# A three-pass fp32 transformer kernel: start from PSUM, diagonals before the weight split, last merge and output projection in halves, last norm's sum on VectorE

### What is the reference?

```python
# block 1, first layer
xn = rms_norm(h, norm_g)
q, k, v, f_logit, o_gate = split(xn @ w_in)

# block 2: every sublayer is h + resid_w * gate * rms_norm(fn(u)), u = rms_norm(h) * (1 + scale) + shift
def token_mixer(u, ...):
    qa, ka, va, qd, kd, vd, ga, gd = split(u @ w_in)
    ya = stick_breaking_attention(qa, ka, va)            # 8 heads of 64
    yd = differential_attention(qd, kd, vd, lam)         # 4 heads, (softmax1 - lam * softmax2) V
    yd = rms_norm(yd, subln) * (1.0 - lambda_init)
    merged = sigmoid(ga) * (ya @ w_branch_sb) + sigmoid(gd) * (yd @ w_branch_da)
    return merged @ w_out

def swiglu(u, w_gate, w_up, w_down):
    return (silu(u @ w_gate) * (u @ w_up)) @ w_down
```

### Which lines change?

At the start the first unit's load is cut into two halves with their own semaphores, ScalarE and VectorE form the high and low parts of the first tiles from PSUM, the copies to `h` follow in pairs, mostly behind the first weights, and the transposition of the vectors moves behind the first unit. In the token mixer, the diagonals of heads 2 and 3 are made before the weight split that they followed. The merge's second half is worked on in quarters, the splits of the output projection's first unit move ahead of the first half's high and low parts, and that unit runs its first four k steps for both output tiles before the last four. In `outer_pair`, which three stages use, the wait for the second unit's second half moves from the first unit's k loop to the second unit's, and the norm's sum stands before the last k step. The last late norm's squares are summed on VectorE and then by one product.

```diff
@@ -403,9 +403,16 @@
 
             def stream(name):
                 for seg in GEMMS[name]["segs"]:
-                    with sp.Fori(0, seg[1][5]) as it:
+                    with sp.Fori(int(seg[0] == 0), seg[1][5]) as it:
                         load_pair(GEMMS[name], seg, it)
 
+            sp.wait_ge(lo_ready, 1)
+            for n in range(2):
+                kts = slice(n * KD // 2, (n + 1) * KD // 2)
+                sp.dma_start(raw[0][:, n * UNIT // 2:(n + 1) * UNIT // 2].rearrange("p (k m) -> p k m", m=UNIT_W),
+                             fox_w[:, kts, 0:UNIT_W]).then_inc(raw_landed[0] if n else w_half_landed, 16)
+            sp.wait_ge(lo_ready, 2)
+            sp.dma_start(raw[1][:, 0:UNIT].rearrange("p (k m) -> p k m", m=UNIT_W), fox_w[:, :, UNIT_W:2 * UNIT_W]).then_inc(raw_landed[1], 16)
             for name in order[:-1]:
...
@@ -550,21 +557,24 @@
 
 
             def first_tiles_hi(g):
-                act.wait_ge(h_ready, 2 * g + 2)
+                act.wait_ge(h_turned, 2 * g + 2)
                 for k in range(2 * g, 2 * g + 2):
-                    ins = nc.scalar.activation(x_hi[:, k, :], h[:, k, :], ACT.Copy, scale=first_gain[:, k:k + 1])
+                    ins = nc.scalar.activation(x_hi[:, k, :], ps[:, k, 0:L], ACT.Copy, scale=first_gain[:, k:k + 1])
                 ins.then_inc(x_hi_ready, 1)
 
             act.wait_ge(gain_ready, 1)
-            for g in range(3):
-                first_tiles_hi(g)
+            first_tiles_hi(0)
+            first_tiles_hi(1)
+            act.wait_ge(w_half_landed, 16)
+            nc.scalar.activation(w_hi[0][:, 0:UNIT // 2], raw[0][:, 0:UNIT // 2], ACT.Copy).then_inc(half_hi, 1)
+            first_tiles_hi(2)
+            first_tiles_hi(3)
             act.wait_ge(raw_landed[0], 16)
-            nc.scalar.activation(w_hi[0][:, 0:UNIT // 2], raw[0][:, 0:UNIT // 2], ACT.Copy).then_inc(half_hi, 1)
-            first_tiles_hi(3)
             nc.scalar.activation(w_hi[0][:, UNIT // 2:UNIT], raw[0][:, UNIT // 2:UNIT], ACT.Copy).then_inc(hi_ready, 1)
             split_hi(0, 1, UNIT)
             act.wait_ge(const_set, 1)
             for g in range(4):
+                act.wait_ge(h_ready, g + 1)
                 nc.scalar.activation(sq[:, 2 * g:2 * g + 2, :], h[:, 2 * g:2 * g + 2], ACT.Square).then_inc(norm_sq, 1)
             inverse_rms(0, L)
             act.wait_ge(vec_ready, 1)
...
@@ -923,9 +933,10 @@
                 tiles = proj2[:, 24 + 8 * s + 4 * it:28 + 8 * s + 4 * it, :]
                 nc.scalar.activation(tiles, tiles, ACT.Sigmoid).then_inc(gates_ready, 1)
 
-            def merge(it):
-                act.wait_ge(merge_lo, it * 2 + 2)
-                nc.scalar.activation(g_hi[:, 4 * it:4 * it + 4, 0:SEQ], merged[0], ACT.Copy).then_inc(merge_hi, 1)
+            def merge(added, tiles):
+                act.wait_ge(merge_lo, added)
+                k = slice(tiles.start % 4, tiles.start % 4 + tiles.stop - tiles.start)
+                nc.scalar.activation(g_hi[:, tiles, 0:SEQ], merged[0][:, k], ACT.Copy).then_inc(merge_hi, 1)
 
             v_out()
             da_exps(0)
@@ -978,10 +989,11 @@
             sigmoids(1, 1)
             sigmoids(1, 0)
             act.preload_act_table_set(LN_EXP)
-            merge(0)
             split_hi(mix_out, 0, UNIT)
-            merge(1)
+            merge(2, slice(0, 4))
             split_hi(mix_out, 1, UNIT)
+            merge(4, slice(4, 6))
+            merge(5, slice(6, 8))
             gemm("mix_out", tile_squares(2), defer=True)
             first_half_hi("glu2_up")
             inverse_rms(7, SEQ)
...
@@ -1239,28 +1251,29 @@
             V.tensor_copy(first_gain, ps[:, 7, L:L + KD]).then_inc(gain_ready, 1)
             dve.wait_ge(gain_ready, 1)
 
-            def first_tile_lo(k):
-                dve.wait_ge(x_hi_ready, k // 2 + 1)
-                ins = V.scalar_tensor_tensor(out=x_lo[:, k, :], in0=h[:, k, :], scalar=first_gain[:, k:k + 1], in1=x_hi[:, k, :].bitcast(F32),
-                                             op0=ALU.mult, op1=ALU.subtract)
-                if k % 2:
-                    ins.then_inc(x_lo_ready, 1)
-
-            for k in range(KD):
-                dve.wait_ge(h_turned, k + 1)
-                V.tensor_copy(h[:, k, :], ps[:, k, 0:L]).then_inc(h_ready, 1)
-                if k == 2:
-                    dve.wait_ge(h_ready, 2)
-                if k >= 2:
-                    first_tile_lo(k - 2)
+            def first_tiles_lo(g):
+                dve.wait_ge(x_hi_ready, g + 1)
+                for k in range(2 * g, 2 * g + 2):
+                    ins = V.scalar_tensor_tensor(out=x_lo[:, k, :], in0=ps[:, k, 0:L], scalar=first_gain[:, k:k + 1], in1=x_hi[:, k, :].bitcast(F32),
+                                                 op0=ALU.mult, op1=ALU.subtract)
+                ins.then_inc(x_lo_ready, 1)
+
+            def first_tiles_out(g):
+                V.tensor_copy(h[:, 2 * g:2 * g + 2, :], ps[:, 2 * g:2 * g + 2, 0:L]).then_inc(h_ready, 1)
+
+            first_tiles_lo(0)
+            first_tiles_out(0)
+            first_tiles_lo(1)
             dve.wait_ge(half_hi, 1)
             V.tensor_tensor(w_lo[0][:, 0:UNIT // 2], raw[0][:, 0:UNIT // 2], w_hi[0][:, 0:UNIT // 2].bitcast(F32), ALU.subtract).then_inc(half_lo, 1)
-            dve.wait_ge(h_ready, KD)
-            first_tile_lo(KD - 2)
-            first_tile_lo(KD - 1)
+            first_tiles_lo(2)
+            first_tiles_lo(3)
             dve.wait_ge(hi_ready, 1)
             V.tensor_tensor(w_lo[0][:, UNIT // 2:UNIT], raw[0][:, UNIT // 2:UNIT], w_hi[0][:, UNIT // 2:UNIT].bitcast(F32), ALU.subtract).then_inc(lo_ready, 1)
+            for g in range(1, 4):
+                first_tiles_out(g)
             split_lo(0, 1, UNIT)
+            sum_squares(0, L)
             dve.wait_ge(vec_turned, 1)
             V.tensor_copy(cols[:, 0, 0:VEC_ROWS[0]], ps[:, VEC_AT[0][0], 0:VEC_ROWS[0]]).then_inc(vec_ready, 1)
             dve.wait_ge(vec_ready, 1)
...
@@ -1892,13 +1904,13 @@
             da_lo(1)
             sb_lo(0)
             da_row_max(2)
+            da_diagonals(2)
             gate_split(3)
             sb_cap(1)
-            da_diagonals(2)
             sb_fail(1)
             da_row_max(3)
+            da_diagonals(3)
             gate_split(4)
-            da_diagonals(3)
             da_scale(2)
             gate_split(5)
             da_lo(2)
...
@@ -1915,37 +1927,53 @@
             sb_lo(3)
             split_lo(branch + 1, 0, UNIT)
 
+            def gate_tiles(it, s, t):
+                at = 24 + 8 * (1 - s) + 4 * it
+                return V.tensor_tensor(merged[s][:, t], proj2[:, at + t.start:at + t.stop, :],
+                                       ps[:, 2 * s + t.start // 2:2 * s + t.stop // 2, :].rearrange("p a (b c) -> p (a b) c", c=SEQ), ALU.mult)
+
             def gated_branch(it, s):
                 read_wait(branch + it, s)
                 dve.wait_ge(gates_ready, 2 * it + s + 1)
                 if s == 0:
                     dve.wait_ge(merge_lo, it * 2 + 1)
-                at = 24 + 8 * (1 - s) + 4 * it
-                V.tensor_tensor(merged[s], proj2[:, at:at + 4, :],
-                                ps[:, 2 * s:2 * s + 2, :].rearrange("p a (b c) -> p (a b) c", c=SEQ), ALU.mult).then_inc(banks_free[s], 1)
-
-            def merge(it):
-                for s in range(2):
-                    dve.wait_ge(banks_free[s], branch + it + 2)
-                V.tensor_tensor(merged[0], merged[0], merged[1], ALU.add).then_inc(merge_lo, 1)
-                dve.wait_ge(merge_hi, it + 1)
-                V.tensor_tensor(g_lo[:, 4 * it:4 * it + 4, 0:SEQ], merged[0], g_hi[:, 4 * it:4 * it + 4, 0:SEQ].bitcast(F32),
-                                ALU.subtract).then_inc(merge_lo, 1)
+                gate_tiles(it, s, slice(0, 4)).then_inc(banks_free[s], 1)
+
+            def add_merged(t):
+                V.tensor_tensor(merged[0][:, t], merged[0][:, t], merged[1][:, t], ALU.add).then_inc(merge_lo, 1)
+
+            def merged_lo(converted, tiles):
+                k = slice(tiles.start % 4, tiles.start % 4 + tiles.stop - tiles.start)
+                dve.wait_ge(merge_hi, converted)
+                V.tensor_tensor(g_lo[:, tiles, 0:SEQ], merged[0][:, k], g_hi[:, tiles, 0:SEQ].bitcast(F32), ALU.subtract).then_inc(merge_lo, 1)
 
             gated_branch(0, 0)
             split_lo(branch + 1, 1, UNIT)
             gated_branch(0, 1)
-            merge(0)
+            for s in range(2):
+                dve.wait_ge(banks_free[s], branch + 2)
+            add_merged(slice(0, 4))
+            split_lo(mix_out, 0, UNIT)
+            merged_lo(1, slice(0, 4))
             gated_branch(1, 0)
-            split_lo(mix_out, 0, UNIT)
-            gated_branch(1, 1)
-            merge(1)
+            read_wait(branch + 1, 1)
+            dve.wait_ge(gates_ready, 4)
+            steps.done(gate_tiles(1, 1, slice(0, 2)))
+            steps.wait()
+            dve.wait_ge(banks_free[0], branch + 3)
```

(61 more changed lines are left out.)

### What did one profiled run look like?

How to read it: one execution, slowest core, us unless ns; L and a number is a source line. 1 busy time by engine, 2 the same in 40 slices (tenths; PEclk the granted TensorE clock), 3 DMA queues, 4 the chain that set the end, 5 groups by cost and what they waited for, 6 DMA issues and landing times.

```text
span 1424.9 us, 28580 instructions
## 1 busy us (share of the span) xinstructions
PE 1356.0 (95%) x11399; PEld 1305.3 (92%) x11399; DVE 978.7 (69%) x1349; ACT 620.2 (44%) x693; POOL 72.0 (5%) x103
## 2 busy tenths in 40 slices
PE   7999999999999998999999899998999898899998
PEld 6998799999999887999999899997999798899986
DVE  5765578887667764888866777866775456796644
ACT  4255454434253344544433444433335463544443
POOL 3000000000001000000000011110010000000000
PEclk9999999999999999999999999999999999999999
DMA  6641155557756323555677588985484244475553
GB/s 203 207 147 60 60 181 174 187 185 203 221 173 185 118 93 116 180 192 189 198 193 221 185 268 270 276 241 176 151 273 133 89 148 148 146 238 177 179 175 119
DMA packets 243787, 252.16 MB, mean 177 GB/s; under 512 B 4793, under 2 KB 228284, under 8 KB 243716
## 3 DMA queue, kind: packets, MB, share of 16 engines
q1 hardware_dynamic: 232448, 211.96, 47.5%
q0 software_dynamic: 11072, 39.14, 8.1%
q10 hardware_dynamic: 196, 0.06, 0.0%
HBM read 250.08 MB, written 1.05 MB: 176 GB/s over the span
## 4 chain that ended last, share of the span: by engine, by line
PE 79%; DVE 9%; ACT 6%; issue 4%; DMA 1%; DVEq 0%; ACTq 0%; SPq 0%
PE ps L2086 63%; PE ps L2695 4%; ACT w_hi L437 3%; DVE w_lo L1042 2%; PE ps L2110 2%; PE ps L2297 1%; PE ps L2308 1%; DVE proj L1062 1%; PE ps L2164 1%; DMA raw<-in_ffn_w_down 1%; PE ps L2054 1%; PE ps L2232 1%; PE ps L2564 1%; PE ps L2259 0%; PE ps L2479 0%
## 5 line engine op out<-in xcount | busy, mean ns | idle before, releaser
L2086 PE MATMUL ps<-x_hi,w_hi 128*128 128x272 f32 (+2 forms) x2080 | 601.5, 289 | 12.0 <-DVE x_lo L1210 4.2
L1042 DVE TENSOR_TENSOR w_lo<-raw,w_hi 128x2048 fp32r<-128x2048 f32 (+1 forms) x187 | 447.8, 2395 | 222.3 <-ACT w_hi L437 221.5
L2086 PE MATMUL ps<-x_lo,w_hi 128*128 128x272 f32 (+2 forms) x2080 | 594.5, 286 | 0.0
L2086 PE MATMUL ps<-x_hi,w_lo 128*128 128x272 f32 (+2 forms) x2080 | 593.8, 285 | 0.0
L437 ACT ACTIVATE w_hi<-raw 128x2048 fp32r<-128x2048 f32 (+1 forms) x187 | 373.2, 1996 | 418.4 <-PE ps L2086 356.7
L2086 PEld LDWEIGHTS ps<-x_hi,w_hi 128*128 128x128 f32 x2080 | 395.3, 190 | 16.0 <-issue 13.7
L2086 PEld LDWEIGHTS ps<-x_hi,w_lo 128*128 128x128 f32 x2080 | 395.6, 190 | 0.0
L2086 PEld LDWEIGHTS ps<-x_lo,w_hi 128*128 128x128 f32 x2080 | 395.3, 190 | 0.3
L2086 PE MATMUL ps<-g_hi,w_hi 128*128 128x256 f32 (+2 forms) x592 | 169.7, 287 | 8.3 <-DVE g_lo L1932 3.0
L2086 PE MATMUL ps<-g_hi,w_lo 128*128 128x256 f32 (+2 forms) x592 | 168.5, 285 | 0.0
L2086 PE MATMUL ps<-g_lo,w_hi 128*128 128x256 f32 (+2 forms) x592 | 168.0, 284 | 0.0
(11 more groups left out here) (358 smaller groups left out, 1451.6 us busy)
## 6 DMA issues: line engine op xcount, KB each, us to landing
raw<-in_ffn_w_gate SPq DMA_DIRECT2D x44, 1024.0 KB, 5.1
raw<-in_ffn_w_up SPq DMA_DIRECT2D x44, 1024.0 KB, 5.2
v_tok<-in_w_ada POOLq DMA_DIRECT2D x72, 512.0 KB, 4.4
raw<-in_ffn_w_down SPq DMA_DIRECT2D x24, 1408.0 KB, 7.1
raw<-in_w_in SPq DMA_DIRECT2D x20, 1024.0 KB, 5.2
raw<-in_fox_w_in SPq DMA_DIRECT2D x16, 1024.0 KB, 5.6
raw<-in_hgrn_w_in SPq DMA_DIRECT2D x16, 1024.0 KB, 5.5
raw<-in_ffn_w_down SPq DMA_DIRECT2D x11, 1024.0 KB, 4.9
```

What stands on the lines that cost most here:

```text
L1042: V.tensor_tensor(w_lo[s][:, 0:size], raw[s][:, 0:size], w_hi[s][:, 0:size].bitcast(F32), ALU.subtract).then_inc(lo_ready, 1)
L2086: ins = T_.matmul(dst, w[:, kt, m * P:(m + 1) * P], x[:, kt, 0:T], start=(kt == 0 and i == 0), stop=(kt == kts - 1 and i == 2))
```

### What were the times without the change?

| | |
|---|---|
| Time, median of 3 (lowest to highest) | 1423.92 us (1422.11 to 1427.04) |
| Profiled execution, time / span | 1426.6 us / 1424.9 us |
| TensorE matmul / weight load busy | 1356.0 us (95%) / 1305.3 us (92%) |
| VectorE / ScalarE / GpSimd busy | 978.7 us (69%) / 620.2 us (44%) / 72.0 us (5%) |
| Chain that ended last | TensorE 79%, VectorE 9%, ScalarE 6%, issue 4%, DMA 1% |
| HBM read | 250.08 MB, 176 GB/s over the span |

### Did it help?

The edit saved 1.4% of the run time.

| | before | after |
|---|---|---|
| Time, median (lowest to highest) | 1423.01 us (1422.05 to 1427.04) | 1403.91 us (1402.71 to 1404.29) |
| Span of the profiled execution | 1424.9 us | 1401.0 us |
| TensorE matmul busy | 1356.0 us | 1341.5 us |
| VectorE / ScalarE busy | 978.7 / 620.2 us | 981.4 / 620.0 us |
| Granted clock, mean | 0.982 | 0.991 |

The medians differ by 19.1 us. The ratio, formed from the executions and not from the medians, is 0.9859 (95% interval 0.9841 to 0.9877), a gain of 17.5 to 22.6 us. Of all executions in this document one, of the kernel with the new start alone, took 5145 us, and it is left out of that kernel's ratio.

What follows compares the result with a forecast made beforehand. TensorE, busy for 95% of the span, was taken to set the end. Gains at four places summed to 11 to 18 us, taken as 13 because removed waits partly return: 1411 us, 8 in 10 between 1406 and 1416.5.

Steps and rivals of the forecast that it cites:

- Where the gains lie: Whole kernel: only TensorE's idle time, slow work and removed work count; gains at start, attention, last merge and last late norm.
- The size: Whole kernel: terms of 11 to 18 us, taken as 13 since removed waits partly return as others; 1411 us predicted.
- The start: First projection: low half of first weights moves to about 11 us, first product to about 13.5; gain 1.4 to 2.7 us.
- The diagonals: Attention, third differential head's turn: the 3.84 us wait and most of the slow clock go; 4 to 6.5 us.
- The merge: Last merge: other output tile's first half fills the 2.97 us wait, last halves come a microsecond earlier; 3 to 4.5 us.
- The late norm: Last late norm: 16 ones-products become two, weights' wait moves behind first unit, about 2 us mostly exposed; net 2.8 to 4 us.
- What could have turned it round: VectorE's added sums and bunched copies delay weight splits, gaps reappear, about 1423 us; within 0.3% 0.04, slower 0.01.

### Why the time fell by more than was forecast

**The main cause of the gain.** The kernel went from 1423.01 to 1403.91 us because TensorE lost four stretches of waiting, extra work and slow clock: at the start, at the attention diagonals, at the last merge and output projection and at the last late norm. Between the two profiled executions these four stages are 3.3, 6.9, 4.4 and 5.3 us shorter, 19.9 us in all. Part of that is the luck of the pair. There are eight traces, of the kernels before and after and of six kernels with parts of the change or with a wait filled, and the same code took different times in them:

| Stage | traces with the old code | traces with the new code | shorter by (mean) |
|---|---|---|---|
| start, to the third unit pair | 34.88 to 36.44 us (6) | 33.11 and 33.28 us | 1.6 to 3.3 us (2.6) |
| diagonals | 18.56 to 19.73 us (5) | 12.80 and 12.81 us | 5.8 to 6.9 us (6.4) |
| merge and output projection | 76.51 to 76.60 us (6) | 72.16 and 72.17 us | 4.3 to 4.4 us (4.4) |
| late norm | 23.81 to 25.43 us (5) | 20.15 and 20.17 us | 3.6 to 5.3 us (4.6) |

The means add up to 18.0 us. Each part put alone into the old kernel was timed at 1.6, 6.8, 4.3 and 5.1 us (intervals of about 2.5 us either way), 17.8 us in sum. The whole change was timed at 17.5 to 22.6 us. So the gains are separate and add up, within what the timing can tell. For the start alone the interval includes no gain, and its gain rests on the traces.

**Where the gains lie: right.** The prediction said that only TensorE's idle time, slow pace and removed work would count, and named these four places. All four gave their gain there.

**The size: too low.** The forecast was 1411 us, from 1406 to 1416.5; 1403.9 us lies outside. The step that failed is the sum, in two places. Its terms were 1.4 to 2.7 us for the start, 4 to 6.5 for the diagonals, 3 to 4.5 for the merge and 2.8 to 4 for the late norm, 11 to 18 us together. By the means above the start, the diagonals and the merge came out inside their terms, near the upper ends, and the late norm above its term. The second place is that the sum of 11 to 18 us was cut to 13, on the ground that removed waits partly return as others. The waits that returned were small: 0.32 us at the start, 1.17 us in the merge and 1.08 us at the late norm, all of them inside the stage times above. So the means give 18.0 us, the upper end of the sum, and 13 was 5 us below it. Such a cut needs a named wait and a price; this one had neither. The remaining 1.1 us between 18.0 us and the medians' 19.1 us is within the interval.

**The start: right.** The first product was forecast at 13.5 us and came at 13.30 (before 16.16). The term of 1.4 to 2.7 us holds on average (2.6 us); the 3.3 us of the two profiled executions lie above it because, of the six traces with the old start, that of the kernel before has the latest first product (16.16 us, the others 15.80 to 16.00) and the latest end of the slow products (22.2 us, the others 19.2 to 21.9). In the kernel after the slow products went from 13.30 to about 17.3 us. The low half of the first weights, forecast at about 11 us, began at 11.97. The Trainium skill says of this clock's gate, on the page "TensorE: Matmul & The Clock Gate", section "What's actually happening", that it is "free-running — it doesn't reset when your kernel starts". By that, the length of the slow start need not go with the first product; the traces agree, with 3.3 to 6.0 us of slow products behind one and the same start.

**The diagonals: right.** The wait of 3.84 us went, and with it the slow pace behind it. That the wait caused the slow pace, which the forecast only assumed, is shown by the kernel that kept the wait and filled it with 30 useless products: the turn started just as late, but took 1.60 us instead of 2.93 (2.24 to 2.93 in the five traces with the wait unfilled), the granted clock behind it was 1.00 instead of 0.50, and the stage got 2.8 us shorter (1.6 us against the shortest of those traces). The idle time thus cost TensorE 1.5 to 1.8 times its own length (5.8 to 6.9 us by 3.84).

**The merge: right.** With only this part the old kernel gained 4.3 us (ratio 0.9970, medians 1424.45 and 1418.83 us). The first half of k of the second output tile filled the hole as forecast. Two waits, 1.39 us ahead of the output projection's first unit and 2.97 us inside it, became one of 1.17 us ahead of it, which ends with VectorE's reading of the PSUM banks. The slow stretch behind the 2.97 us wait went too: the granted clock was 0.84 over the unit before and 1.00 after. It had stood there in all six traces with this wait (0.66 to 0.68 over the 5 us behind it).

**The late norm: mis-sized.** The forecast of 2.8 to 4 us priced the logarithm, exponential and eviction behind the sum at about 2 us, mostly exposed. The chain took 1.8 us (1210.81 to 1212.61), but the last six products covered part of it, and it cost a wait of 1.08 us. That is the term that made the stage's forecast too low: by its own terms, 4 us saved, 1 to 2 for the wait and 2 exposed, it comes to 3 to 4. The 16 products by ones were priced at 4.67 us, what they took in one trace while the pace was low; they took 3.62 us in two other kernels with the old code, and their saving is about 3.0 to 4.1 us. With the new order alone and the 16 products kept, the stage was 18.18 us, against 18.8 to 20.4 us with the old order; the sum on VectorE gave a further 3.0 us.

**What could have turned it round did not.** The forecast feared that VectorE's bunched copies at the start and its added sums at the late norm would make weight splits late. TensorE waited 0.32 us for a split at the start. At the late norm it waited for none: VectorE had finished its four additions 0.18 us before ScalarE gave it the next unit to split.

```profile
1209.54 2.29 DVE L1054 TENSOR_TENSOR w_lo<-raw,w_hi 128x2048 fp32r<-128x2048 f32 x1 [0.18 <-ACT w_hi L444]
```

**What the new order did elsewhere.** Two other stages use the same outer loop. One took 14.5 to 14.6 us with the new order and 14.5 to 15.6 us with the old, the other 12.5 to 13.8 us and 12.5 to 15.3 us. The shortest times are the same, so no gain of the new order is shown there.

**What stays open.** Between the start and the diagonals the kernels have the same code but for those two stages, and the eight traces took from 1074.3 to 1080.8 us for it, with 1074.3 us in a kernel whose code there is unchanged. That the new kernel's trace is 4.0 us shorter there than the old one's is therefore no proof of a gain. Part of the spread is shown to be clock: behind one idle time of 1.42 us the granted clock was 0.79 in three traces and 1.00 in five. What sets it in an execution was not found, and whether the timed medians hold a part of it can't be said: the interval of 17.5 to 22.6 us is too wide to tell 18.0 from 19.9 us.

### What carries over to other kernels?

On an engine that is the bottleneck, price a short wait by its own length plus the slow work behind it: here 3.84 us of waiting cost 5.8 to 6.9 us, and filling the wait with work that is thrown away gave 1.6 to 2.8 us back. A small operation that the bottleneck waits for belongs ahead of a long one that is needed later: two lines moved on VectorE gave 6.8 us of 1424. When the terms of a sum are read from rows, take off only what a named wait takes off, and set the width from the spread between executions of the same kernel, here some 10 us from lowest to highest in 31 of them. A gain read from one trace before and one after holds the luck of both: read the same stage in every trace that has the same code there.

### What did the runs show of the hardware?

Behind some waits of about 3 us and more the slow pace came in every trace: behind the 3.84 us of the diagonals in five traces (turns of 2.24 to 2.93 us, against 1.60 us with the wait filled), behind the 2.97 us of the merge in six. Behind others the granted clock does not follow from the program alone. The same wait of 1.42 us was followed over 8 us by a granted clock of 0.79 in three executions and of 1.00 in five. A wait of 2.83 us was followed by 0.79 over 15 us in the kernel before. In the kernel with the filled wait, whose code is the same up to there, it was followed by 1.00, and so it was in the kernel after (2.82 us of waiting in both). In this order:

```profile
999.00:1014.00 15.00, 14.24 (x96) 14.07 (x96) 8.05 (x15) 5.25 (x8) 0.00 (x0) 0.79 0.01 1
```

```profile
1001.00:1016.00 15.00, 13.32 (x111) 13.18 (x112) 10.65 (x21) 6.94 (x9) 0.00 (x0) 1.00 0.05 12
```

```profile
994.00:1009.00 15.00, 13.44 (x112) 13.31 (x113) 10.68 (x21) 6.79 (x9) 0.00 (x0) 1.00 0.05 16
```

The length of the slow start varies too: 3.3 to 6.0 us in six executions with the same start.

The slow pace may also set in some time after a wait. In the kernel before, products went on at 0.12 us each for 1.5 us behind the 1.86 us wait that ended at 1225.61, and only then fell to 0.21 us:

```profile
1226.93 0.28 PE L2110 MATMUL ps<-x_lo,w_hi 128*128 128x258 f32 x1
1227.05 0.31 PE L2110 MATMUL ps<-x_hi,w_lo 128*128 128x258 f32 x1
1227.17 0.41 PE L2110 MATMUL ps<-x_hi,w_hi 128*128 128x258 f32 x1
1227.38 0.42 PE L2110 MATMUL ps<-x_lo,w_hi 128*128 128x258 f32 x1
```

So a slow stretch does not always stand next to a wait, and what it costs falls on whatever stands there: here on the 16 products by ones, which took 4.67 us. That the 1.86 us wait brought it is not shown: behind the same wait, of 1.89 us, in the kernel with the new merge alone no slow products came, and the 16 took 3.62 us.
